# Where the convolution's tiles and their squares are added: VectorE before one product with ones, in the stage that makes the attention heads

### What does this kernel compute?

```python
def rms_norm(x, g):
    ms = jnp.mean(xf * xf, axis=-1, keepdims=True)
    return xf * lax.rsqrt(ms + RMS_EPS) * g

def mla(c_q, c_kv, k_r, ...):                    # c_q 384 wide, c_kv 256 wide
    q = jnp.matmul(rms_norm(c_q, q_norm_g), w_uq)
    q_nope, q_rope = q[..., :QK_NOPE], q[..., QK_NOPE:]
    q_rope = apply_rope(q_rope, cos, sin)
    kv = jnp.matmul(rms_norm(c_kv, kv_norm_g), w_ukv)
    k_nope, v = kv[..., :QK_NOPE], kv[..., QK_NOPE:]
    k_rope = apply_rope(k_r, cos, sin)
    ...

def pool_mixer(u, w_grp, scale):                 # four groups, windows 2, 4, 8, 16
    mixed = window_mean(u) - u
    return jnp.einsum('bsgc,gcd->bsgd', mixed, w_grp) * scale

def conv_module(u2, dw, db, g, b):               # 31 taps, 512 channels
    z = a * jax.nn.sigmoid(gate)
    z = causal_depthwise_conv(z, dw) + db
    return jax.nn.silu(layer_norm(z, g, b))
```

### What was edited?

The two tiles of squares of the key norm are added on VectorE and go into one product instead of two. The four convolution tiles are added on VectorE by three additions, and the sum goes into one product; it moves from behind the third query unit to behind the first key unit. The same is done with the four tiles of squares of the centred convolution; that product moves from ahead of the third key unit to behind the first value unit. VectorE's order changes: two taps, the inversion and the first evictions come ahead of the last taps, and `pool(2)` and `pool(3)` come behind the centring and behind the additions of the squares. ScalarE's order of evictions, squares and Silu changes. The blocks of SyncE and GpSimd are as before. The diff, without the names of the three new semaphores:

```diff
@@ -629,6 +630,7 @@
     st, qraw, more, rs = ([take(S) for _ in range(2)] for _ in range(4))
     sq = [st[0], st[1], qraw[0], more[0], more[1]]
     qsw, sqc = more, [core.place(m["z_at"] + k * S, S) for k in range(4)]
+    tile_sum, tile_sum_b = sqc[0], sqc[1]
     halves = lambda t: t.rearrange("p (a b) -> p a b", a=2)
     col = lambda t, c: t[:, c * HALF:(c + 1) * HALF]
     dest = {UQ + 4: qraw[0], UQ + 5: qraw[1]}
@@ -705,31 +707,26 @@
                 return t
 
             sums(0, sq[0:3], squared, 0).then_inc(summed, 1)
-            sums(2, sq[3:5], squared, 3).then_inc(summed, 1)
+            sums(2, sq[3:4], kv_squares, 0).then_inc(summed, 1)
             pe.wait_ge(uq_loaded, 16)
             pe.wait_ge(geared, 3)
             for t in range(6):
                 unit(UQ + t, 3, lambda k, c: wuq[:, k, t * P:(t + 1) * P],
                      lambda k, c: col(lat[:, k, :], c))
-                if t == 2:
-                    pe.wait_ge(rooted, 1)
-                    for k in range(4):
-                        pe.wait_ge(tapped[k], TAPS - first_taps[k])
-                        for c in range(2):
-                            ins = pe.matmul(ps[:, c, :], core.col("ones"), col(acc[:, k, :], c),
-                                            start=(k == 0), stop=(k == 3), skip_group_check=True)
-                    ins.then_inc(added, 1)
             pe.wait_ge(ukv_loaded, 16)
             pe.wait_ge(scaled, 2)
             for t in range(4):
-                if t == 2:
-                    pe.wait_ge(rooted, 2)
-                    sums(2, sqc, squared_c, 0).then_inc(var_summed, 1)
                 unit(UKV + t, 2, lambda k, c: wukv[:, k, t * P:(t + 1) * P],
                      lambda k, c: col(lat[:, 3 + k, :], c))
+                if t == 0:
+                    pe.wait_ge(rooted, 1)
+                    sums(0, [tile_sum], tiles_added, 2).then_inc(added, 1)
             for t in range(4):
                 unit(UV + t, 2, lambda k, c: lat[:, 3 + k, (2 * t + c) * P:(2 * t + c + 1) * P],
                      lambda k, c: wukv[:, k, HALF:2 * HALF])
+                if t == 0:
+                    pe.wait_ge(rooted, 2)
+                    sums(2, [sqc[0]], squares_added, 2).then_inc(var_summed, 1)
             pe.wait_ge(pw_loaded, 16)
             for g in range(4):
                 pe.wait_ge(mixed, g + 1)
@@ -762,22 +759,22 @@
                 a.wait_ge(summed, x + 1)
                 root(rs[x], 2 * x, n, "eps_rms", rooted)
             for k in range(4):
+                if k % 2 == 0:
+                    evict(UKV + k // 2)
                 a.wait_ge(centred, k + 1)
                 a.activation(sqc[k], acc[:, k, :], ACT.Square).then_inc(squared_c, 1)
-            for n in range(UKV, UKV + 2):
+            for n in range(UKV + 2, UV + 1):
                 evict(n)
             a.wait_ge(var_summed, 1)
             wait_evicted(a, UQ + 5)
             root(rs[0], 2, 4 * P, "eps_ln", var_rooted)
-            for n in range(UKV + 2, UV):
+            for n in range(UV + 1, POOLED):
                 evict(n)
             for k in range(4):
+                evict(POOLED + k)
                 a.wait_ge(normed, k + 1)
                 a.activation(acc[:, k, :], acc[:, k, :], ACT.Silu, bias=core.col("conv_ln_b", k, k + 1),
                              scale=core.col("conv_ln_g", k, k + 1)).then_inc(shaped, 1)
-                evict(UV + k)
-            for n in range(POOLED, UNITS):
-                evict(n)
 
         @block.vector
         def _(v):
@@ -805,31 +802,49 @@
                 v.tensor_scalar(lat[:, k, :], lat[:, k, :], core.col("q_norm", k, k + 1), None,
                                 ALU.mult).then_inc(geared, 1)
             v.stream_shuffle(ksw, lat[0:ROPE, 5, :], halves_swapped).then_inc(swapped, 1)
+            v.wait_ge(squared, 5)
+            v.tensor_tensor(sq[3], sq[3], sq[4], ALU.add).then_inc(kv_squares, 1)
             pool(0)
-            while min(taps.made) < TAPS:
-                taps.some(1)
-            pool(1)
+            taps.some(2)
             invert(0, rooted, 1, inverted)
             v.wait_ge(inverted, 1)
             evict(UQ)
             evict(UQ + 1)
-            pool(2)
+            while min(taps.made) < TAPS:
+                taps.some(1)
+            evict(UQ + 2)
+            pool(1)
             invert(1, rooted, 2, inverted)
-            evict(UQ + 2)
+            evict(UQ + 3)
             v.wait_ge(inverted, 2)
             for k in range(2):
                 v.scalar_tensor_tensor(lat[:, 3 + k, :], lat[:, 3 + k, :], core.col("kv_norm", k, k + 1), rs[1],
                                        ALU.mult, ALU.mult).then_inc(scaled, 1)
-            evict(UQ + 3)
-            pool(3)
+            def swap(g):
+                wait_evicted(v, UQ + 4 + g)
+                v.stream_shuffle(qsw[g], qraw[g], halves_swapped).then_inc(swapped, 1)
+
+            evict(UQ + 4)
+            for k in range(4):
+                v.wait_ge(tapped[k], TAPS - first_taps[k])
+            v.tensor_tensor(tile_sum, acc[:, 0, :], acc[:, 1, :], ALU.add).then_inc(tiles_added, 1)
+            v.tensor_tensor(tile_sum_b, acc[:, 2, :], acc[:, 3, :], ALU.add).then_inc(tiles_added, 1)
+            v.wait_ge(tiles_added, 2)
+            v.tensor_tensor(tile_sum, tile_sum, tile_sum_b, ALU.add).then_inc(tiles_added, 1)
+            evict(UQ + 5)
+            swap(0)
             v.wait_ge(added, 1)
             for k in range(4):
                 v.scalar_tensor_tensor(halves(acc[:, k, :]), ps[:, 0:2, :], -1.0 / (4 * P),
                                        halves(acc[:, k, :]), ALU.mult, ALU.add).then_inc(centred, 1)
-            for g in range(2):
-                evict(UQ + 4 + g)
-                wait_evicted(v, UQ + 4 + g)
-                v.stream_shuffle(qsw[g], qraw[g], halves_swapped).then_inc(swapped, 1)
+            swap(1)
+            pool(2)
+            v.wait_ge(squared_c, 4)
+            v.tensor_tensor(sqc[0], sqc[0], sqc[1], ALU.add).then_inc(squares_added, 1)
+            v.tensor_tensor(sqc[2], sqc[2], sqc[3], ALU.add).then_inc(squares_added, 1)
+            v.wait_ge(squares_added, 2)
+            v.tensor_tensor(sqc[0], sqc[0], sqc[2], ALU.add).then_inc(squares_added, 1)
+            pool(3)
             invert(0, var_rooted, 1, var_inverted)
             v.wait_ge(var_inverted, 1)
             for k in range(4):
```

More of the change, by code:

```diff
@@ L612, in heads_and_branches @@
      made, turned, levels, pooled, mixed, added, centred, squared_c, var_summed, var_rooted, var_inverted, normed,
-     shaped, pool_steps) = map(sem, (
+     shaped, pool_steps, kv_squares, tiles_added, squares_added) = map(sem, (
          "uq_loaded", "ukv_loaded", "pw_loaded", "trig_loaded", "swapped", "squared", "geared", "summed",
          "rooted", "inverted", "scaled", "made", "turned", "levels", "pooled", "mixed", "added", "centred",
-         "squared_c", "var_summed", "var_rooted", "var_inverted", "normed", "shaped", "pool_steps"))
+         "squared_c", "var_summed", "var_rooted", "var_inverted", "normed", "shaped", "pool_steps",
+         "kv_squares", "tiles_added", "squares_added"))
     at = m["free"]
```

### What does the profiler show before the change?

The page is one execution under the profiler, slowest core; times in us unless marked ns, Lnnn a source line. Parts: engine busy times, 40 slices in busy tenths (PEclk is TensorE's granted clock), DMA queues, the critical chain, the costliest instruction groups (busy, mean ns, idle before and its releaser), DMA issues. The chain is left out here.

```text
span 3029.9 us, 38626 instructions
## 1 busy us (share of the span) xinstructions
PE 2851.2 (94%) x14112; PEld 2294.8 (76%) x14112; DVE 2089.7 (69%) x2214; ACT 1575.9 (52%) x1952; POOL 501.7 (17%) x501
## 2 busy tenths in 40 slices
PE   6998999999999999999999899998999489999998
PEld 4884466788888678888887778887887368888886
DVE  5989454333338688888887843318875679999997
ACT  4111565432222287877786531116662168877884
POOL 0004500000000011111112312009744000000001
PEclk9999999999999999999999999999999789999999
DMA  7112332543236566996216511100014679999996
GB/s 277 48 35 76 121 89 64 184 163 130 114 126 250 186 252 257 408 416 235 90 62 220 183 49 49 49 14 19 32 37 160 236 283 409 407 403 398 400 394 262
DMA packets 144729, 574.68 MB, mean 190 GB/s; under 512 B 18552, under 2 KB 41872, under 8 KB 104528
## 3 DMA queue, kind: packets, MB, share of 16 engines
q1 hardware_dynamic: 116720, 486.05, 42.2%
q0 software_dynamic: 15696, 57.15, 5.7%
q10 hardware_dynamic: 12176, 29.63, 2.8%
HBM read 584.99 MB, written 82.17 MB: 220 GB/s over the span
## 5 line engine op out<-in xcount | busy, mean ns | idle before, releaser
L2103 DVE TENSOR_TENSOR upper_split<-arena,upper_split 128x2048 fp32r<-128x2048 f32 x185 | 413.1, 2287 | 67.1 <-ACT upper_split L2050 65.9
L3647 DVE TENSOR_TENSOR upper_split_experts<-arena,upper_split_experts 128x1024 fp32r<-128x1024 f32 x288 | 337.7, 1222 | 33.6 <-ACT upper_split_experts L3591 33.4
L2050 ACT ACTIVATE upper_split<-arena 128x2048 fp32r<-128x2048 f32 x184 | 339.1, 1914 | 6.9 <-PE banks L177 6.0
L3591 ACT ACTIVATE upper_split_experts<-arena 128x1024 fp32r<-128x1024 f32 x288 | 288.5, 1052 | 83.9 <-PE banks L177 83.8
L175 PE MATMUL banks<-upper_split_experts 128*128 128x512 f32 x768 | 303.4, 395 | 6.1 <-DVE upper_split_experts L3647 3.6
L175 PE MATMUL banks<-upper_split 128*128 128x512 f32 x744 | 296.0, 398 | 6.4 <-PEq L1702 4.0
L177 PE MATMUL banks<-upper_split_experts 128*128 128x512 f32 x768 | 300.4, 391 | 0.0
L176 PE MATMUL banks<-upper_split_experts 128*128 128x512 f32 x768 | 300.2, 391 | 0.0
L177 PE MATMUL banks<-upper_split 128*128 128x512 f32 x744 | 291.1, 391 | 0.0
L176 PE MATMUL banks<-upper_split 128*128 128x512 f32 x744 | 290.9, 391 | 0.0
L175 PEld LDWEIGHTS banks<-upper_split_experts 128*128 128x128 f32 x768 | 145.1, 189 | 36.2 <-issue 4.2
(11 more groups left out here) (496 smaller groups left out, 6322.9 us busy)
## 6 DMA issues: line engine op xcount, KB each, us to landing
arena<-in_exp_up_k SPq DMA_DIRECT2D x124, 1024.0 KB
arena<-in_gate_up SPq DMA_DIRECT2D x96, 1024.0 KB, 8.9
arena<-in_exp_down_k SPq DMA_DIRECT2D x62, 1024.0 KB
arena<-in_down SPq DMA_DIRECT2D x48, 1024.0 KB, 7.9
upper_middle<-in_gate_up SPq DMA_DIRECT2D x32, 1024.0 KB, 8.7
upper_middle<-in_down SPq DMA_DIRECT2D x16, 1024.0 KB, 7.9
y<-arena POOLq DMA_DIRECT2D x31, 512.0 KB, 3.2
arena<-in_merge_w SPq DMA_DIRECT2D x8, 1536.0 KB, 10.2
```

The costliest lines, as they stand in the source:

```text
L2050: a.activation(rounded(high[s]), raw[s], ACT.Copy).then_inc(high_made[up], 1)
L2103: v.tensor_tensor(rounded(low[s]), raw[s], plain(high[s]), ALU.subtract).then_inc(low_made[up], 1)
L3591: a.activation(rounded(high[n % RING][:, half]), raw[n % RAW][:, half], ACT.Copy).then_inc(high_made, 1)
L3647: v.tensor_tensor(rounded(low[n % RING][:, half]), raw[n % RAW][:, half], plain(high[n % RING][:, half]), ALU.subtract).then_inc(low_made, 1)
```

### What were the times without the change?

| what | us |
|---|---|
| median of 3 runs | 3028.72 (3027.35 to 3030.11) |
| span of the profiled execution | 3029.9 |
| TensorE's first product of this stage | 249.45 |
| ScalarE's last eviction of this stage ends | 344.57 |
| TensorE's first product of the attention | 344.88 |
| of the 97 us from 248 to 345: PE busy | 91.21 |
| DVE busy | 61.87 |
| ACT busy | 32.30 |
| POOL busy | 47.27 |
| mean DMA share | 0.41 |

### What did the forecast say?

TensorE was taken as the bound; some 13 us saved, but late `pool(2)` idles it until about 326 us, then some 28 us follow: stage end near 354 instead of 344.6, plus 2 us; 3040 us, 3032 to 3047 in 8 of 10 cases.

### What happened to the run time?

Run time stayed within half a per cent, up by 0.31%.

The kernel after takes 3040.03 us (median of 6 runs, 3038.59 to 3042.97) against 3029.41 us before (median of 6, 3027.35 to 3033.52). The ratio is 1.0031, with a 95% interval from 1.0022 to 1.0041, which is some 7 to 12 us; the medians differ by 10.6 us. The profiled execution after took 3038.59 us, its span is 3036.8 us.

| us of the span | before | after |
|---|---|---|
| ScalarE's first square | 248.34 | 248.20 |
| ScalarE's last operation of the stage ends | 344.57 | 355.14 |
| TensorE's first product of the attention | 344.88 | 355.44 |
| from the first square to that product | 96.54 | 107.24 |

A forecast was written before the change was run, and what follows sets the result against it.

The forecast's parts named there:

- What bounds the stage: TensorE, busy 91 of 97 us; 28 fewer product instructions save about 12.3 us and the 2.88 us stall should go.
- The chain: Late `pool(2)` delays GpSimd's turned keys to about 321 us, their store and ScalarE's eviction; TensorE idles from 306 to about 326.
- The products after the idle time: TensorE's products behind the idle time may start slowly, as the first ones did; 2 us added.
- What follows the value units: Behind TensorE's idle time: value units 13.9 us, variance product 1.7, pooling units, alternating Silu and evictions; some 28 us together.
- "VectorE has room" for seven additions: VectorE gets seven additions in this stage, which it was said to have room for; no time was charged.
- The strongest other side: If the rope's store wait holds up less, value units follow directly: stage ends near 332, kernel 3016 us; faster by over 0.2%: 0.08.

### Why was the prediction right, and where a step of it was wrong?

The main cause of the 10.6 us is the place of one VectorE operation, `pool(2)`, and not the additions. `pool(2)` takes 1.2 us; it reads the window sums of the third pooling group and so frees the buffer that GpSimd's last group needs. With `pool(2)` alone moved back ahead of the fourth query eviction, the changed kernel took 3026.04 us instead of 3040.03; with `pool(2)` and `pool(3)` alone moved late, and no addition, the kernel before took 3041.84 us instead of 3030.05.

- **What bounds the stage.** The prediction took TensorE as the bound and 28 product instructions, 12.3 us, as the gain, with the 2.88 us stall ahead of the third query unit. TensorE has 28 instructions less (14084 instead of 14112), and the stall went. The two terms add to 15.2 us, where the prediction wrote some 13.
- **The chain.** The prediction read that `pool(2)` would end near 303 us, the turned keys be ready near 321 instead of 294, the store queue hold back the first key tile until then, ScalarE wait for the buffer, and TensorE stand idle from 306 to 326. After the change `pool(2)` ended at 300.9, GpSimd had turned the rotary part of the keys (its first rope, behind the last pooling group) at 320.15, ScalarE waited 23.2 us for the store, and TensorE was idle for 20.41 us, until 324.60. The prediction's own terms, 321 and 2.7 us and an eviction of 1.0, give 324.7 for that end and not 326.
- **The products after the idle time.** The prediction added 2 us. The granted clock stood at 0.50 (the level of 1.2 GHz) at the first products behind the 20.41 us of idle time; the first eight took 6.70 us, against 3.60 with the two key stores put ahead of the queue's wait, where TensorE had no idle time ahead of them, so 3.1 us. The Trainium skill, in "TensorE: Matmul & The Clock Gate", section "What's actually happening", has two levels for this clock, the lower as the state after idle time; the trace agrees, with 0.50 here and 1.00 from 333 us on.
- **What follows the value units.** Of its 28 us the prediction left 12.4 for the pooling units with the alternating Silu and evictions; from the first pooled product to the last Silu the trace has 12.0. With the 2 us the prediction's stage ended at 356, 11.4 us later than before; it ended at 355.14.
- **How near the number came.** That 3040 met 3040.03 is in part luck. The forecast growth of 11.4 us was 0.8 over the measured 10.6, and the kernel before had a median of 3029.41 us over six runs where the prediction started from 3028.72 over three; the two nearly cancel.
- **"VectorE has room" for seven additions.** In the kernel after nothing put this to the test: GpSimd stood idle from 280 to 301 us, the additions of the tiles took 1.22 us each, and those of the squares were done by 307.7, long before TensorE came to their product at 331.14. As a claim on what the change is worth without that idle time it was wrong. In the kernel before VectorE was idle for a third of the stage, but with `pool(2)` back in its early place GpSimd works where the additions stand: an addition takes up to 3.36 us instead of 1.2, TensorE waits 2.6 and 1.9 us for the two sums, and the kernel came out 4 us under the one before, not 13. With GpSimd's later work cut to 32 columns as well the additions took 1.2 us, these waits went, and the kernel took 3020.77 us, 11 under the one before. The Trainium skill, in "SBUF — State Buffer", section "Who interferes with whom", says that a VectorE instruction with two SBUF inputs contends with a GpSimd instruction that reads SBUF, and in its section "Summary: rules for kernel authors" that the one that comes second is blocked until the first has finished. The trace agrees: 3.36 us is about the 1.1 us from one addition to the next and the 2.3 us of a rope's operation in turn, while evictions with one input in PSUM stayed at 1.21 us beside GpSimd.
- **The strongest other side.** The prediction said that if the wait for the rope's store held up less, the stage would end near 332 and the kernel take 3016 us (its own 306 and 28 us give 334). That was wrong. With the two key stores ahead of that wait TensorE's idle time went, the last Silu ended at 336.00, and the kernel still took 3039.95 us: the loads of the attention's first heads stand behind the stores of the turned queries in the same queue, the last rope ended at 339.35, and the attention began at 352.06 and waited 3.71 us more for its second head. The late GpSimd chain has two ways to the end of the stage, and the prediction saw one.

The sum, from the traces, beside the stage before, in us, for the kernel after, for the same with `pool(2)` back ahead of the fourth query eviction, and for that with GpSimd's later work cut to 32 columns (a product instruction at full clock is 7.03/16 = 0.44; the tail runs from the first pooled product to ScalarE's last operation of the stage):

| term | kernel after | `pool(2)` early | and GpSimd narrow |
|---|---|---|---|
| 28 product instructions less | -12.3 | -12.3 | -12.3 |
| stall ahead of the third query unit | -2.9 | -2.9 | -2.9 |
| new waits of TensorE ahead of the pooled products | +20.4 | +5.9 | +0.8 |
| products slower behind them | +3.1 | +1.8 | 0 |
| first sums, less slow than before | -1.6 | -1.3 | -0.2 |
| tail (8.2 before, 12.0 in all three) | +3.8 | +3.8 | +3.8 |
| sum | +10.5 | -5.0 | -10.8 |
| stage, measured | +10.7 | -4.1 | -10.5 |

The tail is 3.8 us longer in all three: in ScalarE's new order the four Silu no longer lie between the value evictions but alternate with the pooled ones at the end. It is the largest cost in the last column. Whether it could be shortened was not tried.

### What carries over to other kernels?

Before an operation is moved back in the order of an engine, ask which other engine's chain starts on it, however small it is: `pool(2)` takes 1.2 us, and its place decided 14 us, through GpSimd, a queue that held a store behind its wait for another, and a buffer. Follow such a chain to every place where it comes back, since taking away the one wait that the profile shows may only uncover the next at the same time. And work moved from TensorE to VectorE is priced by what VectorE shows beside GpSimd in that stretch, not by its share of idle time.

### What did the runs show of the hardware that was not expected?

Operations of VectorE with two f32 inputs in SBUF and of GpSimd, running beside each other, slow each other by about the other's length. With the key stores put ahead of the wait for the turned keys, four normalisations of 128x1024 took 11.45 us beside the ropes and 4.63 us alone in the kernel after; the difference is about three rope operations of 2.3 us. The ropes' operations beside them took 3.2 to 3.4 us instead of 2.3. VectorE's reciprocal, with its one input in SBUF, keeps its time: 6.55 us in the kernel before, nearly all of it beside GpSimd's last pooling group, and 6.55 us with GpSimd idle in the kernel with `pool(2)` early and GpSimd's work cut to 32 columns.
